# Moving one SBUF buffer and the start of all buffers in a two-block transformer kernel

## The diff under test

The buffer w2b is allocated directly behind vt instead of behind mod, and 480 unused float32 words (1920 bytes per partition) are allocated ahead of x. The first allocation of the kernel before starts at byte 128 of the partition. Nothing else differs; all views follow their buffers.

```diff
@@ -95,16 +95,17 @@
             self.address[name] = nc.sbuf_base - 4 * math.prod(shape)
             return t
 
+        self.front = sb("front", 480)
         self.x = sb("x", KT, S)
         self.h = sb("h", KT, S)
         self.p = sb("p", IN_T, S)
         self.y = sb("y", KT, S)
         self.ring = sb("ring", 4 * FT * P)
         self.vt = sb("vt", 4, 1024)
+        self.w2b = sb("w2b", 4, 1024)
         self.k = sb("k", K_N)
         self.cols = sb("cols", C_N)
         self.mod = sb("mod", NMOD)
-        self.w2b = sb("w2b", 4, 1024)
         self.cols2 = sb("cols2", C2_N)
```

## The computation

```python
# first block, for each of 2 layers
mod = cond @ ada_w[l] + ada_b[l]
h = _rms_norm(x, norm1_g[l]) * (1.0 + sc1) + sh1
pa, pb, pc, pd = _split(h @ w_in[l], GROUP_COLS)       # 1024 x 2948
x = x + g1 * (y @ w_out[l])                            # y: the four mixers
h = _rms_norm(x, norm2_g[l]) * (1.0 + sc2) + sh2
u = _causal_dwconv(h @ w_up, w_conv, b_conv)           # 1024 x 5632
a, g = jnp.split(u, 2, axis=-1)
x = x + g2 * ((a * jax.nn.silu(g)) @ w_down)           # 2816 x 1024
# second block
q, k, v, r = jnp.split(h @ w_in, ...)                  # 1024 x 3072
x = x + g1 * gla(q, k, v, r)                           # gated linear attention
for e in range(16):                                    # top 2 of 16 per token
    out = out + gates[:, e:e+1] * ((silu(h @ w1[e]) * (h @ w3[e])) @ w2[e])
```

## Where the time went without the edit

| | us |
|---|---|
| median of three runs | 2514.1 |
| lowest and highest run | 2510.41 and 2514.53 |
| span of the profiled execution | 2511.9 |
| TensorE busy in it | 2278.4 |
| VectorE busy | 1586.3 |
| ScalarE busy | 1075.5 |
| GpSimd busy | 123.3 |

### One profiled run, no edit

One profiled execution on the slowest core, in us unless ns is written; L12 is line 12 of the kernel. 1 busy time (PEld: TensorE's weight loads), 2 busy tenths in 40 slices (PEclk: granted clock), 3 DMA queues, 4 the chain that ended last, 5 costly groups with the idle time before them and its releaser, 6 DMA issues. The chain is left out here.

```text
span 2511.9 us, 31949 instructions
## 1 busy us (share of the span) xinstructions
PE 2278.4 (91%) x11361; PEld 1818.4 (72%) x11361; DVE 1586.3 (63%) x2278; ACT 1075.5 (43%) x1628; POOL 123.3 (5%) x201
## 2 busy tenths in 40 slices
PE   5998689899999999878899999999999888799995
PEld 4776566678887777656667888787877676588884
DVE  6655656555567565564765555774633774699997
ACT  3444244343342234343344333423333443588884
POOL 0001100000000000101000000000000000011112
PEclk9999899999999999989999999999999899799997
DMA  8640010222325356100012232445634001699996
GB/s 317 218 159 6 1 34 1 84 84 92 96 96 187 118 181 216 47 1 1 34 51 76 94 98 95 156 154 175 211 109 151 17 2 44 263 409 412 413 411 232
DMA packets 95433, 348.32 MB, mean 139 GB/s; under 512 B 12360, under 2 KB 14520, under 8 KB 95056
## 3 DMA queue, kind: packets, MB, share of 16 engines
q1 hardware_dynamic: 88688, 323.67, 36.1%
q0 software_dynamic: 3888, 14.16, 1.5%
q10 hardware_dynamic: 2736, 8.92, 0.9%
HBM read 333.55 MB, written 21.54 MB: 141 GB/s over the span
## 5 line engine op out<-in xcount | busy, mean ns | idle before, releaser
L500 PE MATMUL ps<-a_hi,w_hi 128*128 128x512 f32 x1344 | 545.7, 406 | 28.6 <-DVE h_lo L406 17.9
L502 PE MATMUL ps<-a_hi,w_lo 128*128 128x512 f32 x1344 | 537.5, 400 | 0.0
L501 PE MATMUL ps<-h_lo,w_hi 128*128 128x512 f32 x1280 | 507.6, 397 | 0.0
L464 DVE TENSOR_TENSOR w_lo<-ring,w_hi 128x1024 fp32r<-128x1024 f32 x178 | 218.2, 1226 | 377.5 <-ACT w_hi L459 377.0
L459 ACT ACTIVATE w_hi<-ring 128x1024 fp32r<-128x1024 f32 x178 | 187.9, 1058 | 511.4 <-PE ps L502 505.9
L500 PEld LDWEIGHTS ps<-a_hi,w_hi 128*128 128x128 f32 x1344 | 255.4, 190 | 98.2 <-issue 26.6
L502 PEld LDWEIGHTS ps<-a_hi,w_lo 128*128 128x128 f32 x1344 | 255.4, 190 | 63.4
L501 PEld LDWEIGHTS ps<-h_lo,w_hi 128*128 128x128 f32 x1280 | 243.5, 190 | 60.8 <-issue 2.9
L3392 DVE TENSOR_TENSOR moe_w_lo<-p,moe_w_hi 128x1024 fp32r<-128x1024 f32 x204 | 240.2, 1221 | 17.8 <-ACT moe_w_hi L3489 12.2
L3489 ACT ACTIVATE moe_w_hi<-p 128x1024 fp32r<-128x1024 f32 x204 | 216.2, 1063 | 68.3 <-PE ps L3432 50.4
L2139 PE MATMUL ps<-p_lo,down_hi 128*128 128x512 f32 x352 | 137.9, 392 | 0.0
(11 more groups left out here) (648 smaller groups left out, 4209.1 us busy)
## 6 DMA issues: line engine op xcount, KB each, us to landing
ring<-in_ffn_up SPq DMA_DIRECT2D x88, 512.0 KB, 3.4
ring<-in_w_in SPq DMA_DIRECT2D x72, 512.0 KB, 5.1
p<-in_moe_gate SPq DMA_DIRECT2D x68, 512.0 KB, 7.2
p<-in_moe_up SPq DMA_DIRECT2D x68, 512.0 KB, 6.9
p<-in_moe_down SPq DMA_DIRECT2D x68, 512.0 KB, 8.6
vt<-in_ada SPq DMA_DIRECT2D x64, 512.0 KB, 3.9
p<-in_ada SPq DMA_DIRECT2D x48, 512.0 KB, 5.7
down_raw<-in_ffn_down SPq DMA_DIRECT2D x32, 704.0 KB, 4.9
```

Source lines behind the costliest of these rows:

```text
L464: self.c.nc.vector.tensor_tensor(self.c.w_lo[:, s % 2, :], self.c.slot(s), self.c.w_hi[:, s % 2, :].bitcast(F32), ALU.subtract).then_inc(s ...
L500: nc.tensor.matmul(bank, c.w_hi[:, s % 2, at], hi(kt), start=(kt == self.order[0]), stop=False)
L501: nc.tensor.matmul(bank, c.w_hi[:, s % 2, at], lo(kt), start=False, stop=False)
L502: return nc.tensor.matmul(bank, c.w_lo[:, s % 2, at], hi(kt), start=False, stop=(kt == self.order[-1]))
```

## On the chip

The edit saved 1.0% of the run time.

The changed kernel takes 2487.13 us at the median (2485.38 to 2489.28, four runs), against 2513.26 us for the kernel before in the same sessions: a ratio of 0.9899, 95% interval 0.9885 to 0.9913. Both profiles have 31949 instructions; only addresses differ.

What follows compares the result with a forecast made beforehand. TensorE's product rate was taken as the bound where a_hi streams. Gains of 25.6 and 2.9 us sum to 28.5 us; with up to 1 us from loads and a few lost to waits, it forecast 2486 us, range 2479 to 2500.

Steps and rivals of the forecast that it cites:

- Only addresses change, and TensorE's pace is the time where a_hi streams: Between 440 and 740 us TensorE is busy 290.5 of 300 us, so the rate of successive products sets the time.
- Threes of products with a_hi would go from 0.700 to 0.680 us: Sets of three products streaming a_hi would reach the pace seen with h_lo and y_lo, 20 ns less each.
- The reason given, that a_hi lies off a boundary: w2b, holding a_hi, starts 356 bytes past a multiple of 2048; this was said to cost 20 ns a three.
- The size, 28.5 us for all threes with a_hi: About 1280 threes in long TensorE-bound runs, 25.6 us, plus 192 alternating with well placed tiles at 15 ns, 2.9 us.
- A few microseconds for waits on the split of the next weights: Where TensorE then waits for the next weights to be split, a few microseconds of the gain may be lost.
- Up to 1 us from the loads of the first 60 us: Other buffers going from 128 to 0 bytes: up to 1 us for first loads, DMA engines 83% busy.
- The way to the other side: common boundaries make readers disturb each other, 2528 us: About 700 threes at 0.680 us would take 0.700, 14 us more; chance of slower by over 0.2%: 0.03.

## Review

### Why the prediction was right, and where its reason was wrong

The prediction was 2486 us with a range of 2479 to 2500, and 2487.13 us were measured. The main cause of the gain is that the move of w2b gives the operand streamed from it (a_hi, the high part of the activations) the same address remainder as the weights in ring that are loaded into the array beside it; each set of three products with a_hi (a three) then takes 0.680 us and no longer 0.700 us. The steps of the prediction:

**Only addresses change, and TensorE's pace is the time where a_hi streams.** Right. The kernels have the same 31949 instructions; the three stretches with a_hi in them gave 24.8 of the 25.7 us by which the span fell, and TensorE's busy time fell by 27 us.

**Threes of products with a_hi would go from 0.700 to 0.680 us.** Right. Seventeen took 11.90 us before and 11.56 us after, and 275 without a pause took 192.50 us before and 187.00 us after. It is the move of w2b that does it: with w2b moved and nothing allocated in front the kernel took 2488.13 us, with the front alone 2511.78 us.

**The reason given, that a_hi lies off a boundary.** This is the step that failed. The prediction took the start itself, 356 bytes past a multiple of 2048 and at no multiple of 8, for the cost, and a multiple of 2048 for the cure. With every large buffer 4 bytes past a multiple of 2048 the kernel took 2486.06 us, as fast as the changed one; with a_hi alone 64 bytes past a multiple of 2048, and the rest at multiples, it took 2511.97 us, as slow as before. What counts is the difference between two addresses: that of the operand being streamed and that of the weights being loaded into the array. With a_hi and all other streamed operands of these products where the change puts them, and only the weight buffer ring at another remainder, 64 bytes further, the kernel took 2520.35 us, and products that had never been slow, without a_hi, went from 0.680 to 0.700 us a three. In the kernel before the difference was 356 - 128 = 228 bytes. The changed kernel is fast since all large buffers share one remainder, not since that remainder is zero. That the number came out in spite of the wrong reason was luck: the change makes the starts round and equal at once.

That it is the address, and not what the other engines do meanwhile, shows within one output tile of the feed-forward-down product of the kernel before. The weights come from ring throughout; 7 threes that stream h_lo (remainder 128, as the weights) take 4.76 us, 0.680 us each, and the 7 right behind them that stream a_hi take 4.88 us, 0.697 us each (the last 4 of them 0.700 us):

```profile
768.01 0.39 PE L2138 MATMUL ps<-h_lo,down_hi 128*128 128x512 f32 x1
...
772.77 0.39 PE L2138 MATMUL ps<-h_lo,down_hi 128*128 128x512 f32 x1
...
773.46 0.40 PE L2138 MATMUL ps<-a_hi,down_hi 128*128 128x512 f32 x1
...
778.34 0.40 PE L2138 MATMUL ps<-a_hi,down_hi 128*128 128x512 f32 x1
```

The Trainium skill, in "TensorE: Matmul & The Clock Gate" (section "Step-by-step: what each phase is for"), says that TensorE has two independent read ports into SBUF and that loading the next weights "doesn't steal SBUF read bandwidth from the running matmul". The runs here do not agree for these float32r products of 512 columns: moving the weight buffer to another remainder, 64 bytes further, slowed threes from 0.680 to 0.700 us, a little under 3%, so the pace does depend on where the two operands lie towards each other. The measurement decides. Where in the chip the two meet, and whether it is the product's own weights or those loaded for the next one, no run here can show, as both lie in one buffer.

**The size, 28.5 us for all threes with a_hi.** Over-sized by about 4 us. The term counted 1280 threes at 20 ns and 192, those which alternate with other tiles, at 15 ns; the stretches gave 24.8 us. The 20 ns were exact where TensorE streams without a pause; what was missed is that the starts of some stages take part of the gain back. The first input projection is one: its 192 threes should have given 3.8 us, and the stretch to the first output product gave 1.0. Part of that is the clock: TensorE had waited 3.5 us for h_lo and began at the lower level (1.2 GHz), with products 0.43 us apart. In the kernel before they sped up at 44.17 us, in the changed one at 45.81 us, although it had begun 1.3 us earlier. The window behind it shows a lower granted clock, before:

```profile
39.00:60.00 21.00, 17.92 (x70) 13.92 (x71) 15.54 (x23) 8.71 (x12) 0.00 (x0) 0.88 0.55 197
```

and after:

```profile
39.00:60.00 21.00, 19.23 (x71) 15.09 (x72) 14.32 (x21) 7.70 (x11) 0.00 (x0) 0.84 0.51 178
```

The next wait of TensorE ends at 54.98 us before and 54.86 us after, so the early start was nearly used up there. The start of the second block is another. Its first product of a_hi comes at 1725.99 us before and 1702.41 us after, at the lower level in both; the products speed up 4.4 us later before (1730.40 us) and 5.7 us later after (1708.10 us). The 13 us ahead of it show the same, before:

```profile
1713.00:1726.00 13.00, 12.12 (x71) 10.95 (x69) 10.05 (x17) 6.44 (x9) 0.00 (x0) 0.77 0.31 90
```

and after:

```profile
1689.40:1702.40 13.00, 12.11 (x68) 11.09 (x67) 10.42 (x18) 6.44 (x9) 0.00 (x0) 0.70 0.34 101
```

From the last product of the layer ahead (1713.2 us before, 1689.1 us after) to the end of the 104 threes that follow (1805.6 and 1781.0 us), the changed kernel gained 0.6 us and not the 2.1 us of 104 times 20 ns. That is 1.5 of the 2.4 us which the last stretch with a_hi lacks (about 612 threes, 12.2 us expected, 9.8 found).

**A few microseconds for waits on the split of the next weights.** They did not come: TensorE's waits for w_lo in the `Linear` products were 10.3 us in all before and 10.5 us after.

**Up to 1 us from the loads of the first 60 us.** Not shown. The first a_hi product came at 41.0 and 40.1 us in the two profiles without the front and between 38.8 and 40.4 us in those with it, so the ranges overlap; and the front alone gave a ratio of 0.9995 (0.9985 to 1.0005), in which 1 us can't be told from none.

**The way to the other side: common boundaries make readers disturb each other, 2528 us.** It did not happen, and the truth is nearer its opposite: sharing a remainder is what removes the disturbance. When the weights alone lay at another remainder than everything else, all threes slowed down, to 0.700 us outside the expert stage and to 0.686 us in it, and the kernel took 33 us more than the changed one.

### What to carry to other kernels

Where TensorE streams without a pause, compare the starts of successive products of one shape in the timeline: a steady 233 ns against 227 ns per product in another stage at the same clock was the sign here that an address was behind it. Give the buffers of stationary operands (the weights loaded into the array) and of moving operands (those streamed) the same remainder modulo 256 bytes (which remainder did not matter here: 0, 4 and 128 were alike), and keep small odd-sized tables from being allocated between them. When a change makes two things true at once, here "round" and "equal", try a kernel that has one without the other before believing either.

### What the runs showed that was not expected

- A product of 512 float32r columns starts every 0.680/3 = 0.227 us when weights and stream agree in remainder, and every 0.233 us with a difference of 36, 64 or 228 bytes. A difference of 256 bytes cost nothing. A difference of 32 bytes gave 0.231 us (0.694 us a three) in the feed-forward-up product, but the full 0.233 us in the feed-forward-down product of the same kernel, where 7 threes with a_hi took 774.43 - 769.53 = 4.90 us. Why is open.
- One operand at another remainder slows its neighbours too: in a three, the product that streams h_lo, which agrees with the weights, is spaced like the two that stream a_hi (in the kernel before, starts 0.23 to 0.24 us apart throughout).
- In the expert stage the weights moved by 64 bytes cost less: 0.686 us a three, and 2.4 us in 309. The stage as such is not the reason: with w2b and not ring 64 bytes off, the threes of this stage that load he_hi took the full 0.700 us (6 in 4.20 us), and VectorE was as busy there (244.8 of 250 us in both kernels). Why is open.
- In the changed kernel the stretch of the expert weights took 1.7 us less than before. That he_hi and he_lo in w2b came into step with ring is the likely reason: in the four kernels where they agree the stretch took 307.9 to 309.4 us, in the five where w2b is off 310.3 to 311.2 us. The tail behind it took 1.7 us more, which was not looked into.
